# Two-layer decoder trunk: attention memory products and convolution taps placed elsewhere

**Trace summary.** The page is one execution under the profiler, slowest core; times in us unless marked ns, Lnnn a source line. Parts: engine busy times, 40 slices in busy tenths (PEclk is TensorE's granted clock), DMA queues, the critical chain, the costliest instruction groups (busy, mean ns, idle before and its releaser), DMA issues.

```text
span 1845.6 us, 25811 instructions
## 1 busy us (share of the span) xinstructions
PE 1762.5 (95%) x8571; PEld 1476.0 (80%) x8571; DVE 1516.7 (82%) x1828; ACT 1144.6 (62%) x1295; POOL 84.6 (5%) x165
## 2 busy tenths in 40 slices
PE   6999889999998999898999999999999999999998
PEld 6587769878888888697788888888888888888786
DVE  5769776587776997755898999989899899999898
ACT  5234335454444325442778878888888887887785
POOL 4000001001000000011000000000000000000100
PEclk9999999999999999998999999999999999999999
DMA  7354535386755466445999999999999999999994
GB/s 240 122 209 176 183 114 172 125 284 228 267 174 178 147 207 227 135 140 194 350 387 364 397 380 369 396 364 388 393 362 397 366 386 398 351 404 360 353 406 162
DMA packets 192998, 519.30 MB, mean 281 GB/s; under 512 B 9336, under 2 KB 56840, under 8 KB 191640
## 3 DMA queue, kind: packets, MB, share of 16 engines
q1 hardware_dynamic: 184640, 491.29, 72.4%
q0 software_dynamic: 7280, 25.73, 3.8%
q10 hardware_dynamic: 1000, 1.27, 0.2%
HBM read 491.52 MB, written 26.74 MB: 281 GB/s over the span
## 4 chain that ended last, share of the span: by engine, by line
PE 83%; DVE 9%; ACT 3%; issue 2%; DMA 2%; POOL 0%; ACTq 0%; DVEq 0%; POOLq 0%; SPq 0%
PE ps L858 23%; PE ps L860 23%; PE ps L859 23%; DVE w_lo L724 3%; PE ps L916 2%; PE ps L896 2%; PE ps L861 1%; PE ps L863 1%; PE ps L862 1%; ACT w_hi L721 1%; PE ps L1296 1%; DMA ring<-in_w_in 1%; DVE arena L603 1%; PE ps L1100 1%; PE ps L1178 1%
## 5 line engine op out<-in xcount | busy, mean ns | idle before, releaser
L858 PE MATMUL ps<-w_hi,x_hi 128*128 128x512 f32 x1272 | 503.4, 396 | 19.9 <-DVE w_lo L724 8.7
L859 PE MATMUL ps<-w_lo,x_hi 128*128 128x512 f32 x1272 | 498.2, 392 | 0.2 <-issue 0.2
L860 PE MATMUL ps<-w_hi,x_lo 128*128 128x512 f32 x1272 | 498.2, 392 | 0.0
L745 DVE TENSOR_TENSOR w_lo<-ring,w_hi 128x1024 fp32r<-128x1024 f32 x288 | 333.4, 1221 | 18.8 <-issue 6.2
L858 PE MATMUL ps<-w_hi,a_hi 128*128 128x512 f32 x752 | 299.8, 399 | 12.9 <-DVE a_lo L2132 7.3
L721 ACT ACTIVATE w_hi<-ring 128x2048 fp32r<-128x2048 f32 x103 | 196.5, 1914 | 182.8 <-PE ps L860 101.6
L724 DVE TENSOR_TENSOR w_lo<-ring,w_hi 128x2048 fp32r<-128x2048 f32 x103 | 235.1, 2290 | 85.5 <-ACT w_hi L721 81.0
L858 PEld LDWEIGHTS ps<-w_hi,x_hi 128*128 128x128 f32 x1272 | 240.6, 189 | 72.4 <-issue 14.3
L742 ACT ACTIVATE w_hi<-ring 128x1024 fp32r<-128x1024 f32 x284 | 282.6, 1055 | 23.5 <-PE ps L860 19.3
L860 PE MATMUL ps<-w_hi,a_lo 128*128 128x512 f32 x752 | 295.4, 393 | 0.0
L859 PE MATMUL ps<-w_lo,a_hi 128*128 128x512 f32 x752 | 295.0, 392 | 0.0
(11 more groups left out here) (335 smaller groups left out, 1855.4 us busy)
## 6 DMA issues: line engine op xcount, KB each, us to landing
ring<-in_moe_w_gate_up SPq DMA_DIRECT2D x104, 1024.0 KB
trigT<-in_moe_w_gate_up SPq DMA_DIRECT2D x64, 1024.0 KB
ring<-in_moe_w_down SPq DMA_DIRECT2D x40, 1024.0 KB
v<-in_moe_w_gate_up SPq DMA_DIRECT2D x32, 1024.0 KB
trigT<-in_moe_w_down SPq DMA_DIRECT2D x32, 1024.0 KB
ring<-in_w_in SPq DMA_DIRECT2D x28, 1024.0 KB
memT<-in_moe_w_gate_up SPq DMA_DIRECT2D x24, 1024.0 KB
memT<-in_moe_w_down SPq DMA_DIRECT2D x24, 1024.0 KB
```

What stands on the lines that cost most here:

```text
L745: self.eng.tensor_tensor(lo, src, hi.bitcast(F32), ALU.subtract).then_inc(low_done[self.who], 1)
L858: pe.matmul(o, hi, w_h, start=start, stop=False)
L859: pe.matmul(o, hi, w_l, start=False, stop=False)
L860: return pe.matmul(o, lo, w_h, start=False, stop=stop)
```

**Old kernel.**

- median of 3 runs: 1851.8 us (1847.3, 1851.92, 1851.8)
- profiled execution: 1847.96 us, its span 1845.6 us
- TensorE busy: 1762.5 us (95%)
- VectorE busy: 1516.7 us (82%)
- ScalarE busy: 1144.6 us (62%)
- chain that ended last: PE 83%, DVE 9%, ACT 3%, issue 2%, DMA 2%

**Reference program.**

```python
mem_n = rmsnorm(mem, mem_norm_g)                      # (1, 256, 1024), the same for both layers
for i in range(DEPTH):                                # DEPTH = 2
    hn = rmsnorm(h, norm_mix_g[i])
    proj = hn @ w_in[i]                               # conv GLU input | S5 input | gates
    y_a = conv_branch(u_conv, ...)                    # GLU -> causal depthwise conv (31 taps)
                                                      # -> LayerNorm -> swish -> @ w_conv_pw
    y_b = ssm_branch(u_ssm, ...)                      # S5 scan -> GELU -> GLU projection
    h = h + (g_a * y_a + g_b * y_b) @ w_out[i]
    # cross attention: k and v depend on the memory alone
    q = (rmsnorm(h, norm_xattn_g[i]) @ w_q[i])
    k, v = jnp.split(mem_n @ w_kv[i], 2, axis=-1)
    h = h + softmax(q k^T / 16) v @ w_o[i]            # 4 heads
    # dense SwiGLU (width 2816) after layer 0, top-2-of-8 expert SwiGLU (width 3584) after layer 1
    ...
```

**Change tried.** The first value product of layer 1 (`("v", 0)`) is taken out of the mixing list and stands at the start of the layer; the inverse tables' last columns and the transposes of the normalised rows are issued between its two chunks. It writes the PSUM banks 6 and 7, outside the ring of banks. The split of the memory (`mem_hi`, `mem_lo`) moves to the end of the dense mixer. Key piece `("k", 1, 0)` of layer 0 and `("k", 1, 1)` of layer 1 move to just before the convolution branch's last product (`ya`). In layer 0, 28 instead of 10 taps stand among the table builds, and 20 instead of 36 after the states.

```diff
@@ -116,8 +116,12 @@
     for l in range(L):
         if l == 1:
             inputs(3)
-        for i in range(4):
-            add([("hT", l, i)])
+        if l == 1:
+            add([("hT", l, i) for i in range(4)] + [("v", l, 0, t) for t in range(TT)],
+                [(("a", "w_kv", l, D, c), True, "dve") for c in range(2)])
+        else:
+            for i in range(4):
+                add([("hT", l, i)])
         for kind, n0 in (("cg", CW), ("ca", 0)):
             for i in range(2):
                 add([(kind, l, i)], [(("c", "w_in", l, n0 + 256 * i), True, "dve")])
@@ -226,13 +230,13 @@
 
 TAB_G, TAB_T, TAB_Q, TABS = 0, 2, 3, 5
 MIX = ([("us",), ("memT",), ("ct",), ("v", 0), ("gx", 0), ("kt", 0), ("v", 1), ("gx", 1), ("kt", 1), ("k", 0, 0), ("k", 0, 1),
-        ("gx", 2), ("kt", 2), ("k", 1, 0), ("k", 1, 1), ("gx", 3), ("kt", 3), ("inj", 0), ("gt", 0), ("inj", 1), ("gt", 1),
+        ("gx", 2), ("kt", 2), ("k", 1, 1), ("gx", 3), ("kt", 3), ("inj", 0), ("gt", 0), ("inj", 1), ("gt", 1),
         ("cv", 0), ("gt", 2), ("y",), ("cv", 1), ("yT",), ("gt", 3), ("zg", 0), ("za", 0), ("mean",), ("zg", 1), ("var",),
-        ("rs",), ("za", 1), ("ln",),
+        ("rs",), ("za", 1), ("ln",), ("k", 1, 0),
         ("ya", 0), ("ya", 1)],
-       [("us",), ("v", 0), ("v", 1), ("k", 0, 0), ("k", 0, 1), ("inj", 0), ("inj", 1), ("gt", 0), ("gt", 1), ("y",),
-        ("k", 1, 0), ("k", 1, 1),
-        ("gt", 2), ("yT",), ("gt", 3), ("mean",), ("zg", 0), ("var",), ("za", 0), ("rs",), ("zg", 1), ("ln",), ("za", 1),
+       [("us",), ("v", 1), ("k", 0, 0), ("k", 0, 1), ("inj", 0), ("inj", 1), ("gt", 0), ("gt", 1), ("y",),
+        ("k", 1, 0),
+        ("gt", 2), ("yT",), ("gt", 3), ("mean",), ("zg", 0), ("var",), ("za", 0), ("rs",), ("zg", 1), ("ln",), ("za", 1), ("k", 1, 1),
         ("ya", 0), ("ya", 1)])
 MEM_SPLIT = ((), (("v", 0), ("v", 1), ("k", 0, 0), ("k", 0, 1)))
 BUILD_X, BUILD_C = (5, 7, 9), (6, 8, 10)
@@ -563,9 +567,13 @@
 
         block = ctx.enter_context(nc.Block())
 
+        def apart(name):
+
+            return (name[0] == "o" and name[2] == 0) or name[0:3] == ("v", 1, 0)
+
         def bank_of(name):
 
-            return ps[:, 6 + name[3], :] if name[0] == "o" and name[2] == 0 else bank(AT[name])
+            return ps[:, 6 + name[3], :] if apart(name) else bank(AT[name])
 
         def loop_bank(name):
 
@@ -844,7 +852,7 @@
                 pe.wait_ge(sema, sig[id(sema)])
 
             def begin(name):
-                if not (name[0] == "o" and name[2] == 0):
+                if not apart(name):
                     wait_bank(pe, AT[name])
                 task[0] += 1
                 return bank_of(name)
@@ -1024,10 +1032,18 @@
 
             for l in range(L):
 
+                def mix_columns():
+
+                    if l == 1:
+                        need(h_ready, 2 * TT)
+                        x_columns(1, 3)
+                    transposes([("hT", l, i) for i in range(4)], hn, hn_ready)
+
                 if l == 1:
-                    need(h_ready, 2 * TT)
-                    x_columns(1, 3)
-                transposes([("hT", l, i) for i in range(4)], hn, hn_ready)
+                    pe.wait_ge(mem_lo_ready, 1)
+                    token_major([("v", l, 0, t) for t in range(TT)], mem_hi, mem_lo, KD, between={(1, 0): mix_columns})
+                else:
+                    mix_columns()
                 for kind in ("cg", "ca"):
                     for i in range(2):
                         channel_major([(kind, l, i)], x_hi, x_lo, fresh=(kind == "cg" and i == 0))
@@ -1458,8 +1474,8 @@
 
             def copy_out(name, dst, sema, func=ACT.Copy, scale=1.0):
 
-                o = result(name)
-                nc.scalar.activation(dst, o[:, 0:512], func, scale=scale).then_inc(sema, 1)
+                result(name)
+                nc.scalar.activation(dst, bank_of(name)[:, 0:512], func, scale=scale).then_inc(sema, 1)
                 note(sema, 1)
                 free_bank(name)
 
@@ -1530,10 +1546,10 @@
                     h_sums(((0, 0), (0, 1), (1, 0), (1, 1)))
                     x_high("hT", l, ROW_MIX)
                     x_copies(1, 3)
+                    for t in range(TT):
+                        copy_out(("v", l, 0, t), v[:, t, 0:BLK], kv_ready)
                 for i in range(2):
                     copy_out(("cg", l, i), tg[:, i, :], tanh_ready, ACT.Tanh, 0.5)
-                if l == 1:
-                    nc.scalar.activation(flat(mem_hi), flat(memT), ACT.Copy).then_inc(mem_hi_ready, 1)
                 if l == 1:
                     t_copies(1, 3)
                 for item in MIX[l]:
@@ -1599,7 +1615,10 @@
                                 act.wait_ge(tanh_used, u - 1)
                             copy_out(("zg", l, n, t), tg[:, t, :], tanh_ready, ACT.Tanh, 0.5)
                     elif kind == "ln":
-                        split.upto(("rs", l) if l == 0 else ("za", l, 1, 1))
+                        if l == 0:
+                            split.to(splits_before(TRUNK.bound[("ya", l, 0, 1)]))
+                        else:
+                            split.upto(("za", l, 1, 1))
                         note(lnz_ready, 1)
                         nc.scalar.activation(tp[:, 0:2, :].rearrange("p i n -> p (i n)"),
                                              conv[:, :, :].rearrange("p c n -> p (c n)"), ACT.Tanh,
@@ -1665,6 +1684,7 @@
                             q = BUILD_C.index(b)
                             t_copies(1, q)
                             b_copies(1, q + 1)
+                    nc.scalar.activation(flat(mem_hi), flat(memT), ACT.Copy).then_inc(mem_hi_ready, 1)
                     split.upto(("fdn", len(FPIECE_END) - 1, 1, 1))
                 else:
                     split.to(len(SPLIT_AT))
@@ -2005,8 +2025,6 @@
                 if l == 0:
                     V.sem_inc(upad_ready, 1)
                 else:
-                    note(mem_hi_ready, 1)
-                    V.tensor_tensor(flat(mem_lo), flat(memT), flat(mem_hi).bitcast(F32), ALU.subtract).then_inc(mem_lo_ready, 1)
                     link(V.memset(hs[:, :, :, 0:1], 0.0))
 
                 def decays():
@@ -2159,9 +2177,12 @@
                             turns(V, steps.by, settle, 0, (16,))
                         elif q == 1:
                             turns(V, steps.by, settle, 0, (32,))
+                            conv_taps(8)
                         elif q == 2:
                             link(V.memset(hs[:, :, :, 0:1], 0.0))
-                            conv_taps(10)
+                            conv_taps(12)
+                        else:
+                            conv_taps(8)
                     low(0, 0)
                     low(0, 1)
                     t_close(0, 3)
@@ -2173,7 +2194,7 @@
                     dve.wait_ge(tq_stored, 64)
                     states(1, (2, 0))
                     low(2, 1)
-                    conv_taps(36)
+                    conv_taps(20)
                     to_tokens(0)
                     to_tokens(1)
                     low(3, 0)
@@ -2194,7 +2215,7 @@
                     decays()
                     conv_taps(10)
                     for ahead_ in range(5):
-                        split.to(splits_before(TRUNK.bound[("v", l, 0, 1)] + 1 + ahead_))
+                        split.to(splits_before(TRUNK.bound[("us", l, 1)] + 1 + ahead_))
                         conv_taps(10)
                     dve.wait_ge(gq_stored, 128)
                     dve.wait_ge(tq_stored, 128)
@@ -2312,6 +2333,9 @@
                         if b >= 1:
                             piece = [b <= x for x in FPIECE_END].index(True)
                             a_low(("fT", b - 1), 2 * (b - 1 - (FPIECE_END[piece - 1] if piece else 0)))
+                        if b == FBLK:
+                            note(mem_hi_ready, 1)
+                            V.tensor_tensor(flat(mem_lo), flat(memT), flat(mem_hi).bitcast(F32), ALU.subtract).then_inc(mem_lo_ready, 1)
                         if b in FPIECE_END:
                             piece = FPIECE_END.index(b)
                             for t in range(TT):
```

**Outcome.** About level: a run takes 0.28% more time than it did.

The changed kernel took 1854.91 us (median of 16 runs, 1849.61 to 1860.96); the kernel before took 1848.61 us in 16 runs beside it. The ratio is 1.0028, interval 1.0016 to 1.0041: slower by some 5 us, where 9 us less were forecast. (The forecast started from 1851.8 us, the median of 3 runs; over 16 runs the kernel before is 3.2 us faster than that.) The profiled execution took 1855.92 us, its span is 1853.6 us (before: 1845.6 us). TensorE is busy for 1767.0 us (before 1762.5), VectorE for 1515.7 (1516.7), ScalarE for 1144.6 (1144.6). The work is the same, so the 8 us between the spans are waits and half-clock stretches.

What follows compares the result with a forecast made beforehand. The prediction took TensorE as the busy engine of the mixing stage, with gaps waiting for VectorE and ScalarE to fill. Boundary 5 us plus key pieces 4 us, taps nothing, made 9 of 1851.8 us, so 1843 us, range 1833 to 1850 us.

Steps and rivals of the forecast that it cites:

- The step that failed: Key pieces, both layers: 7 us a layer could be hidden before the last branch product, less the late ring slot's price.
- late ring buffer: Before the last branch product: unsplit key piece holds its ring slot, delaying the output product's first chunk; 4 to 5 us a layer.
- the first term: Key pieces: 7 us a layer could be hidden in TensorE's wait before its last branch product, before the ring slot's price.
- The boundary: Between the layers: the value product fills TensorE's gap, giving 7 us; counted as 5 us because VectorE is nearly full behind it.
- the sum: Key pieces: 2 to 3 us of 7 remain in each layer, booked as 4 to 5 us in both.
- Layer 0: Its key piece before the last branch product: 7 us hidden less 4 to 5 us, so 2 to 3 us remain.
- The taps of layer 0: Taps moved into the table stage: take no time away from anything seen there; counted as nothing.
- The rival that the prediction named: Ring slot costs 7 us and more in both layers, full VectorE returns no boundary gain: about 1858 us; slower by over 0.3% 0.08.

**Why the prediction was wrong.**

The forecast was 1843 us (9 us faster); measured were 1854.91 against 1848.61 us, ratio 1.0028 (1.0016 to 1.0041). Three facts of the kernel are needed for what follows. Weights come in chunks of 1 MB through a ring of three buffers. Most chunks are split first, into a high part by ScalarE and a low part by VectorE. The moved key pieces are not split: TensorE reads their chunks from the ring itself, and the buffer is free only when it is through.

The main cause is the second layer's key piece, moved from behind the state outputs to just before the last product of the convolution branch. Put back alone, it brings the changed kernel to 1845.36 us, ratio 0.9980 to the kernel before; moved alone in the kernel before, it makes that one slower to 1855.82 us, ratio 1.0046. It costs 8.5 to 8.9 us by itself, and the rest of the change is a gain of 3.7 us. A difference of two ratios is uncertain by some 3 us here, so the cost of the move is clear of noise, and the smaller items below are less so.

**The step that failed: a product taken out was booked as its own duration.** The prediction said that 7 us of key piece could be hidden in each layer, less 4 to 5 us for a late ring buffer. In layer 1 the first term, a gain of 7 us at the old place, came out as a loss of 3.3 us. It read the place where the piece was to go and not the place that it left. There, two unsplit key pieces of 14.05 us covered 12.9 us in which the weights of gate product 2 were loaded and split, a load that cannot start before the state outputs free a ring buffer. With one piece gone TensorE waited 7.1 us, and then ran 14 matmuls at a granted clock of 0.50, so that the gate product took 13.9 us instead of 11.1 us. The stretch from the state outputs to the variance grew from 43.8 to 47.1 us although 7 us of work had left it. With the piece left out of the kernel altogether the time was 1851.37 us, 6.0 us more than with the piece at its old place (5.2 us by the ratios): there, the work was free, and its absence was not. The trace of the kernel before told it: TensorE went from the key pieces, begun at 683.26 us, into the gate product at 696.97 us without a wait, the load of the gate's weights started with them, at 683.21 us, and their low part was ready at 696.15 us.

**Why one piece less cost more than 7 us of cover.** The engines split up to two chunks ahead of a result. The plan looks ahead by a count of chunks, split or not. With two unsplit chunks behind the state outputs there was nothing to split; with one, ScalarE had to wait for the gate chunk before it copied the last state output, at 689.28 instead of 683.21 us, and VectorE did the transpose and ten taps after that, ahead of the chunk's low part. With those taps behind the splits the wait fell to 3.05 us and the time to 1848.88 us (ratio 1.0006, 4.1 us less).

**The late ring buffer was right, in mechanism and size.** It was priced at 4 to 5 us a layer. In layer 1 the stretch from the convolution branch's variance to the last columns ahead of the attention grew from 42.3 to 47.5 us. With the late pieces of both layers reading a tile at hand, with no chunk loaded and no ring buffer held, the same matmuls at the same place cost next to nothing: 1844.30 us, 7.9 us under the changed kernel by the ratios, and the stretch took 42.6 us. By comparison with the kernel that leaves the piece out, setting it down at the new place costs 3.7 us by the ratios and 5.2 us by the trace. One slip in the sum: 2 to 3 us left in each layer make 4 to 6 us in both, not 4 to 5; it changes nothing in the outcome.

**The boundary was right in direction and a little high.** It was put at 5 us. With the boundary product and the memory's split back in their old order the kernel took 1857.86 us (ratio 1.0046 against 1.0028), so it is worth about 3.3 us, by intervals that just overlap. The first product behind it was forecast some 4 us later; it started at 576.07 us, where the kernel with the old order had it at 572.87 us and left layer 0 at the same time. The prediction took off 2 us because VectorE was nearly full behind the boundary. What held the gain back was rather the order on VectorE: 4.8 us went into a wait for the split of the first key piece, which did not exist before. That split stood behind 30 taps, where the kernel before has one split after each ten, and VectorE was busy for 35.95 us of the 40 us from 600 to 640 us (before: 39.26). No run moved those taps alone, so this is read from the trace and not tested.

**Layer 0 came to about nothing, not to 2 us.** What remains of the ratios for it is 0.4 us, which is within the noise. There the old place did give time back: TensorE reached the transposes of the state outputs at 195.24 instead of 200.53 us, and over all profiles at 191.7 to 195.5 us in five with this layer 0 against 198.1 and 200.5 us in two with the old one. Then the tail took it again, from 72.1 to 79.0 us, 4.7 us of it by the chunk in the ring. The taps of layer 0 moved with the piece, and the prediction had counted nothing for them; no run separates the two.

**The range and the chances.** The range of 1833 to 1850 us had no room for an old place that costs time; slower by over 0.3% had a chance of 0.08. The rival that the prediction named, 1858 us by the ring buffer's full cost and a full VectorE, was near in its time by luck: the late buffer cost 4 to 5 us a layer and not 7, the boundary kept a gain of some 3 us, and the loss at the old place was not in it.

The Trainium skill, "Perfetto Trace Analysis", section "Optimization Strategy", says that the same gap repeating on an engine that should be saturated can mean that there are too few buffers for the next tile. The traces agree as far as the cause of the gaps goes: both new waits, 7.1 us at the gate and 4.8 us at the merged branches, follow a load that starts as TensorE frees one of three ring buffers. No run had a fourth buffer, so what one would give is not shown.

**What to carry to other kernels.**

Before work is moved off a busy engine, read what it covers where it stands: start at its first instruction and look for a load or a split that starts there and is needed when it ends. If there is one, taking work away brings something only down to that length, and beyond it the engine waits instead. Here 14.05 us of work lay over 12.9 us of load and split, so no more than about 1 us could be had, and 7 us were taken. In a ring of few buffers, a chunk that is read unsplit holds its buffer until its product is done (here from 723.51 to 755.58 us), so count which later chunk inherits the buffer and who needs that one first; and a look-ahead that counts chunks changes its reach when a chunk with nothing to do is moved.

**What the runs showed of the hardware.**

Of two loads of 1 MB that started 0.45 us apart, the first was there much earlier. In the changed kernel the first gate chunk started at 682.21 us and took 5.17 us; the next one started at 682.66 us, and ScalarE could begin on it only at 691.44 us, 8.8 us later. In the kernel before, the first gate chunk was the second of such a pair: it started at 683.21 us behind a key chunk (682.76 us) and was there for ScalarE at 691.92 us, 8.7 us later. Being the first of the pair gave the changed kernel back 3.5 us of what it lost.

After its 7 us without work TensorE had a granted clock of 0.50, and matmuls of 512 columns started 0.43 us apart until about 703 us, where they start 0.23 us apart otherwise; a wait of 7.1 us thus cost 9.9 us. In the kernel with ten taps put behind the splits a wait of 3.05 us stood before the same level: from 696.3 to 700.0 us the granted clock was 0.50. The Trainium skill, "TensorE: Matmul & The Clock Gate", Part 1, names these two levels, 1.2 GHz when the engine has idled and 2.4 GHz when it has been busy. The trace agrees: the granted clock is 0.50 from 697 to 703 us of the changed kernel and 1.00 from 683 to 690 us of both kernels; values between, such as 0.71 from 690 to 697 us, are means of stretches in which it changed.
